# A hybrid attention and pooling layer on eight cores: activations in halves, the next rows normed in the merge, a third filler bank, a reordered beginning and casts on GpSimd

**Profile.** How to read it: one execution, slowest core, us unless ns; L and a number is a source line. 1 busy time by engine, 2 the same in 40 slices (tenths; PEclk the granted TensorE clock), 3 DMA queues, 4 the chain that set the end, 5 groups by cost and what they waited for, 6 DMA issues and landing times.

```text
span 2561.3 us, 36718 instructions; the slowest of 8 cores (2538.8 to 2561.3 us)
## 1 busy us (share of the span) xinstructions
PE 2031.6 (79%) x11784; PEld 1029.1 (40%) x11784; DVE 977.0 (38%) x1909; ACT 1163.7 (45%) x1565; POOL 603.7 (24%) x894
## 2 busy tenths in 40 slices
PE   2589898898885599954568988888988865599995
PEld 1344444444442244422234444444454432244442
DVE  2344454454432221113343544543545423222234
ACT  2156666666664311112213666665666644221122
POOL 2021122323113332310002223232333223322210
PEclk9699999999997799977779999999999998799998
DMA  9222412413322133353324346254454443125115
GB/s 158 64 42 42 57 27 42 54 32 46 52 34 33 18 41 34 34 98 131 127 95 68 49 57 72 46 68 52 58 64 59 63 59 33 17 49 53 17 53 194
DMA packets 325217, 153.37 MB, mean 60 GB/s; under 512 B 240300, under 2 KB 311980, under 8 KB 325032
## 3 DMA queue, kind: packets, MB, share of 16 engines
q0 software_dynamic: 238208, 63.45, 26.0%
q1 hardware_dynamic: 86824, 87.57, 11.3%
HBM read 163.12 MB, written 51.30 MB: 84 GB/s over the span
## 4 chain that ended last, share of the span: by engine, by line
PE 63%; ACT 13%; issue 9%; DVE 6%; DMA 5%; POOL 4%; ACTq 0%; DVEq 0%; POOLq 0%; SPq 0%
PE psZ L984 10%; PE psP L833 9%; ACT AT L1050 8%; PE psP L843 6%; PE psZ L911 6%; PE psP L984 5%; PE psO L967 5%; PE psZ L940 4%; PE psZ L924 4%; PE psP L872 4%; POOL S L1281 3%; PE psO L984 2%; PE psZ L996 2%; DVE hn L1093 1%; DMA xt<-xp 1%
## 5 line engine op out<-in xcount | busy, mean ns | idle before, releaser
L1050 ACT ACTIVATE AT<-psZ 128x1024 bf16<-128x1024 f32 (+3 forms) x344 | 304.8, 886 | 492.2 <-PE psZ L940 454.4
L833 PE MATMUL psP<-hT,W 128*128 128x512 bf16 (+1 forms) x1792 | 426.2, 369 | 13.8 <-DVE ktokb L1115 5.7
L1173 DVE TENSOR_TENSOR acc<-acc,SP 128x512 bf16<-128x512 bf16 (+3 forms) x584 | 249.9, 428 | 441.2 <-ACT SP L1045 412.6
L1038 ACT ACTIVATE E<-psZ 128x1024 f32<-128x1024 f32 (+3 forms) x344 | 303.4, 882 | 57.5 <-PE psZ L914 33.9
L1045 ACT ACTIVATE SP<-E 128x1024 bf16<-128x1024 f32 (+3 forms) x344 | 313.6, 912 | 0.2
L911 PE MATMUL psZ<-qT,kT 128*128 128x512 bf16 (+3 forms) x640 | 180.8, 353 | 139.5 <-ACT AT L1050 139.0
L843 PE MATMUL psP<-W,hT 128*128 128x256 bf16 x2048 | 265.2, 275 | 2.4 <-DVE qT L1101 1.7
L833 PEld LDWEIGHTS psP<-hT,W 128*128 128x128 bf16 x1792 | 161.9, 101 | 194.5 <-issue 52.7
L843 PEld LDWEIGHTS psP<-W,hT 128*128 128x128 bf16 x2048 | 199.5, 99 | 60.2 <-issue 9.0
L1222 POOL DMA_DIRECT2D W<-w_in x128 | 113.7, 906 | 458.9 <-PE psP L833 312.4
L940 PE MATMUL psZ<-acc,negones 128*128 128x512 bf16 (+3 forms) x576 | 165.1, 354 | 50.6 <-DVE acc L1173 48.5
(11 more groups left out here) (145 smaller groups left out, 2735.5 us busy)
## 6 DMA issues: line engine op xcount, KB each, us to landing
W<-w_in POOLq DMA_DIRECT2D x128, 256.0 KB, 7.3
xt<-xp SPq DMA_DIRECT2D x32, 512.0 KB, 6.5
k_p<-kvst SPq DMA_DIRECT2D x128, 128.0 KB, 1.9
v_p<-kvst SPq DMA_DIRECT2D x128, 128.0 KB, 2.3
o<-xp SPq DMA_DIRECT2D x32, 512.0 KB, 4.0
y_p<-o SPq DMA_DIRECT2D x32, 512.0 KB, 2.9
...
```

Source lines behind the costliest of these rows:

```text
L833: ins = e.matmul(ps[u.b][:, 0:p.wd], lhsT=W[p.u.slot][:, kc, col, :], rhs=hT[:, kc, p.t0:p.t0 + p.wd], start=kc == 0, stop=kc == KC - 1)
L1038: e.activation(out=E[i % 2][0:K, a:b], in_=psZ[z.b // 2][0:K, a:b], func=AF.Exp).then_inc(s_e, 1)
L1050: e.activation(out=ATb[0:K, a:b], in_=psZ[z.b // 2][0:K, a:b], func=AF.Exp).then_inc(free[z.b], 1)
L1173: e.tensor_tensor(out=un["out"][0:K, a0:a0 + n], in0=un["in"][0:K, a0:a0 + n], in1=sp[0:K, off:off + n], op=ALU.add).then_inc(s_acc, 1)
```

**Timings so far.**

| | us |
|---|---|
| time, median of 3 runs | 2565.04 (2562.71 to 2727.39) |
| the profiled execution's own time | 2563.13 |
| span of its slowest core (core 5) | 2561.3 |
| PE busy in the span | 2031.6 (79%) |
| ACT busy | 1163.7 (45%) |
| DVE busy | 977.0 (38%) |
| POOL busy | 603.7 (24%) |

**Reference program.**

```python
h = rmsnorm(x, norm_g)
q, k, v, ga, u, gb, mg = split(h @ w_in)            # 8 heads x 128 for q, k, v, ga
z = q @ k.T / sqrt(128)                             # per head; key s < query t only
log_beta = log_sigmoid(z)
log_1m = where(mask, log_beta - z, 0)               # = -softplus(z)
after = reverse_cumsum(log_1m) - log_1m             # sum over the keys between s and t
att = where(mask, exp(log_beta + after), 0) @ v
# pooling: group g (256 channels) has a trailing mean over 2, 4, 8 or 16 rows
p = (trailing_mean(u, 2 ** (g + 1)) - u) @ w_pool[g] * pool_scale
m = sigmoid(mg_a) * ((att * silu(ga)) @ w_br_a) + sigmoid(mg_b) * ((p * silu(gb)) @ w_br_b)
y = rmsnorm(x + m @ w_out, final_g)
# outputs: y, and k, v and the last 15 rows of u, for the prompts and the sample
```

**Change tried.**

1. **Halves.** Where a pair is wider than 512, SP and AT are each issued as two activations of up to 512 columns, with a signal of their own. B is ordered by half (sum within the block, then carry, for the first half, then for the second) and signals twice; scores and C wait for each half-bank by itself. `run_pe` before AT spends 0.8 of a pair's filler share.
2. **The norm of sequence 1 moves into the merge of sequence 0.** x is loaded twice: once for 17 squares on ACT, one each in merge steps 2 to 18, then one logarithm and one exponential over all rows' factors, then again for the products on DVE. The last 8 merge steps go by row chunk, and after a chunk's last step two tiles are transposed per step into its place in hT. The last tile is turned in the out stage, which has six o buffers in GBT's place; its first loads wait for the end of the merge.
3. **Banks.** psT goes; psP has three banks, shared by fillers and all transposes.
4. **Beginning.** x tiles are the first loads on SP (four, then the gain, then the others after the first weight unit), in 11 buffers; pool_scale, w_pool and weight units 1 and 2 come later; hT is copied by ACT in sequence 0; the constant part of POOL has a semaphore for a drain; the spool rows are loaded and turned here.
5. **Casts.** DVE makes one copy of a key/value group (to kvst); POOL casts kvst to ktokb and vtok. Keys' transposes wait for the cast, and DVE's copy waits for the cast of two groups earlier.
6. **Pool groups** go in reverse (four levels first, one level last), in sequence 0 one head later; the combine step and the matmuls are delayed behind the next u group.

The core of the diff (plan first: pool halves, fillers, merge, out stage, beginning):

```diff
+NXS = 11
+NXL = 3
+NO = 6
...
-HALVES = {0: [0], 1: [1], 2: [2], 3: [3], 4: [4], 5: [5], 6: [], 7: [6, 7]}
+HALVES = [{0: [], 1: [0], 2: [1], 3: [2], 4: [3], 5: [4], 6: [5], 7: [6, 7]},
+          {0: [0], 1: [1], 2: [2], 3: [3], 4: [4], 5: [5], 6: [], 7: [6, 7]}]
...
+        g = 3 - half // 2
...
-                    late = [("bg", 0.65, pbf)]
-                else:
-                    out.append(late + pieces + sums)
-                    out.append([("bg", 0.65, pbf)])
+                out.append(late + pieces + sums)
+                late = [("bg", 0.65, pbf)]
+                out += zps
+                zps = []
...
+        for half in HALVES[min(s, 1)][h]:
...
-            run_pe(total * (k + 0.5) / nh)
+            run_pe(total * (k + 0.8) / nh)
```

```diff
+            if xin1 and i == 0:
+                for _ in range(NXL):
+                    plan_xin(nxt, xin1.pop(0), first_mt)
+            elif squares:
+                for _ in range(1 if NQ > 2 else 2):
+                    if squares:
+                        plan_square(squares.pop(0)[0])
+                    if xin1:
+                        plan_xin(nxt, xin1.pop(0), first_mt)
+            elif not factors:
+                for (r, a, b) in ((DS, 0, 1), (128, 1, len(tiles))) if tiles[0] == TT else ((128, 0, len(tiles)),):
+                    add("nrs", s=nxt, n=tick("factor"), rows=r, x=dict(sq=count["square"], a=a, b=b))
...
+                    plan_norm(norms.pop(0)[0])
+                    plan_xin(nxt, xin2.pop(0), first_mt)
+            elif norm_q:
+                for _ in range(2):
+                    t = norm_q[0].tt if norm_q else TT + 1
+                    if t == TT or (t < TT and done.get(7, 0) > t // 4):
+                        plan_turn(all_bank())
+                        if norms:
+                            plan_norm(norms.pop(0)[0])
+                        if xin2:
+                            plan_xin(nxt, xin2.pop(0), first_mt)
+        return norms, xin2
...
+        for k in range(NO - 2):
             add("xload", x=outs[k])
```

```diff
+    load_next(0)
+    add("consts")
...
+            plan_xin(s, order[0], 0)
+            add("gload", s=s, x=dict(mt=0))
+            for k in range(1, NXS):
+                plan_xin(s, order[k], 0, 0 if k < 4 else 64)
+                if k == 3:
+                    add("sload")
+            add("seq", s=s, x=dict(out=None))
...
+                plan_turn()
+                if k == 12:
+                    load_next(1)
+                    plan[-1].x = dict(hn=k, use=None)
```

And on the engines: B on PE, SP and AT on ACT, the copy of keys and values on DVE, the casts on POOL, the x loads of the out stage on SP:

```diff
                     sp = SPb[i % 2]
-                    w.wait_ge(s_sp, i + 1)
                     for c0 in range(0, x["n1"], 512):
+                        w.wait_ge(s_sp, x["lw"] - (1 if c0 + 512 < x["n1"] else 0))
                         a, b = max(c0, x["n0"]), min(c0 + 512, x["n1"])
                         ins = e.matmul(zt[0:K, a:b], lhsT=negtri[0:K, 0:K], rhs=sp[0:K, a:b], start=False, stop=True,
                                        skip_group_check=True)
-                    for un in x["units"]:
...
+                        ins.then_inc(s_logw, 1)
```

```diff
                         w.wait_ge(s_acc, pair_acc[i - 2])
                     w.wait_ge(s_e, i + 1)
-                    e.activation(out=SPb[i % 2][0:K, a:b], in_=E[i % 2][0:K, a:b], func=AF.Ln, bias=1.0).then_inc(s_sp, 1)
+                    c = min(b, 512)
+                    e.activation(out=SPb[i % 2][0:K, a:c], in_=E[i % 2][0:K, a:c], func=AF.Ln, bias=1.0).then_inc(s_sp, 1)
+                    if b > 512:
...
-                    w.wait_ge(s_logw, i + 1)
+                    w.wait_ge(s_logw, x["lw"] - (1 if b > 512 else 0))
                     w.wait_ge(s_av, i)
-                    e.activation(out=ATb[0:K, a:b], in_=psZ[z.b // 2][0:K, a:b], func=AF.Exp).then_inc(free[z.b], 1)
+                    c = min(b, 512)
+                    e.activation(out=ATb[0:K, a:c], in_=psZ[z.b // 2][0:K, a:c], func=AF.Exp).then_inc(free[z.b], 1)
+                    if b > 512:
+                        w.wait_ge(s_logw, x["lw"])
+                        e.activation(out=ATb[0:K, 512:b], in_=psZ[z.b // 2][0:K, 512:b], func=AF.Exp).then_inc(free[z.b2], 1)
```

```diff
                     w.wait_ge(s_kv[sl], 32 * (p.n // 2))
+                    w.wait_ge(s_kvb, x["kvb"])
                     w.wait_ge(full[u.b], u.f)
-                    e.tensor_copy(out=kvst[sl][:, :, :, :].rearrange("p j t c -> p t j c"), in_=pv)
-                    e.tensor_copy(out=vtok[p.h % 2][:, p.tt:p.tt + 2, :], in_=pv[:, :, 1, :])
-                    e.tensor_copy(out=ktokb[:, p.tt % 8:p.tt % 8 + 2, :], in_=pv[:, :, 0, :]).then_inc(free[u.b], 1)
+                    e.tensor_copy(out=kvst[sl][:, :, :, :].rearrange("p j t c -> p t j c"), in_=pv).then_inc(free[u.b], 1)
...
+                elif p.kind == "kv_ev":
+                    sl = p.n % 2
+                    w.wait_ge(free[p.use.b], p.use.k + 1)
+                    e.tensor_copy(out=ktokb[:, p.tt % 8:p.tt % 8 + 2, :], in_=kvst[sl][:, 0, :, :])
+                    e.tensor_copy(out=vtok[p.h % 2][:, p.tt:p.tt + 2, :], in_=kvst[sl][:, 1, :, :]).then_inc(s_kvb, 1)
...
+                    w.wait_ge(s_mt, x["mt"])
+                    w.wait_ge(s_yo[n % NO], 16 * (n // NO))
+                    e.dma_start(out=ob[n % NO][0:x["rows"], :], in_=x["src"]).then_inc(s_xo[n % NO], 16)
```

More of the change, by code:

```diff
@@ L347, in tr @@
         def tr():
-            hold["use"] = bank(7)
+            hold["use"] = pj_bank()
             add("kt", s=s, h=h, g=g, use=hold["use"], x=dict(src=ready[("v", s, h, 4 * g + 3)]))
@@ L393, in pool_groups, with pool @@
             for j in range(2):
-                pieces = group("u", s, 0, u, tc, t0, wd, ("u", s, g, tc, j), last=end and j == 1, j=j, p=p)
-                def pool(p=p, j=j):
+                pieces = group("u", s, 0, u, tc, t0, wd, ("u", s, g, tc, j), j=j, p=p)
+                def pool(p=p, j=j, end=end):
                     x = dict(p, u=ready[("u", s, g, p["tc"], j)], lev=count.get("lev", 0), nfix=count.get("fix", 0),
@@ L403, in pool @@
                     add("pool", s=s, g=g, j=j, x=x)
+                    if end and j == 1:
+                        load_next(u.slot)
                 def pbf(p=p, j=j):
@@ L424, in zpe @@
                     ready[("z", s)] = hold["use"]
-                out.append([("pe!", 0.45 if wd == 512 else 0.1, zp), ("ev", 0.75 if wd == 512 else 0.28, zpe)])
+                zps.append([("pe!", 0.45 if wd == 512 else 0.1, zp), ("ev", 0.75 if wd == 512 else 0.28, zpe)])
+        out.append(late)
+        out += zps
         return out
     def gate_groups(s, half):
-        g = half // 2
+        g = 3 - half // 2
         u = BU[(s, g)]
@@ L506, in a1 @@
                 chain["u"] = 0
-                add("zero", n=chain["n"], s=s)
+                add("zero", n=chain["n"], s=s, x=dict(hn=count["norm"]))
             p["chain"] = chain["n"]
@@ L610, in flush, with first_pool_weights @@
                     run_pe(state["spent"] + 0.3)
+        def first_pool_weights():
+            load_next(2)
+            plan[-1].x = dict(hn=count["norm"], use=PU[(s, 0)].last)
+            add("scales")
         lump(s, 0)
@@ L661, in plan_merge @@
             add("pout", s=s, n=tick("pout"), x=dict(uh=uh, dst=dst, bb=[all_bank(), all_bank()], pool=count["pool"]))
-        for j in range(8):
-            u = MU[(s, j)]
-            for (tc, t0, wd) in cl:
-                st = add("merge", s=s, j=j, u=u, tc=tc, t0=t0, wd=wd, n=tick("merge"),
-                         x=dict(bb=[all_bank() for _ in range(4)], gat=ready[("gat", s, tc)], z=ready[("z", s)]))
-                u.last = st.x["bb"][2]
-            load_next(u.slot)
-            if j == 0:
-                add("fgload", s=s, n=count["merge"])
+        nxt = s + 1 if s < LAST else None
@@ new lines, in plan_merge @@
+        steps = [(j, c) for j in range(6) for c in cl]
+        if nxt is None:
+            steps += [(j, c) for j in (6, 7) for c in cl]
+        else:
+            steps += [(j, c) for c in cl for j in (6, 7)]
+        tiles = [] if nxt is None else ([TT] if nxt == LAST else []) + list(range(TT))
+        squares = [(k, tt) for k, tt in enumerate(tiles)]
+        norms = [(k, tt) for k, tt in enumerate(tiles)]
+        xin1, xin2 = list(tiles), list(tiles)
+        first_mt = count.get("merge", 0) + 1
@@ L715, in run_pieces @@
             f()
-    for slot in range(3):
-        load_next(slot)
-        if slot == 0:
-            add("consts")
+    load_next(0)
+    add("consts")
     for s in range(NSEQ):
-        add("seq", s=s, x=dict(out=last_out.get("u")))
         prj = proj_groups(s, 0)
@@ L745, in build_nc @@
                 gi += 1
+            for half in range(2):
+                add("spool", half=half, use=pj_bank())
         else:
+            add("seq", s=s, x=dict(out=last_out["u"]))
             for it in prj:
                 run_pieces(it)
-        if s == LAST:
-            for half in range(2):
```

(5 more changed lines are left out.)

433 lines of the change are left out of this document (257 added, 176 removed).

**After the run.** Run time went down by 17.7%.

The changed kernel takes 2103.0 us in its profiled execution, 2113.8 in the median of its four runs: a ratio of 0.823 (95% interval 0.812 to 0.834) to the kernel before, and beside the later experiments once more 0.823 (0.821 to 0.825). The forecast was 2107, the range 2020 to 2240. The changed kernel is read on core 2 where no other core is named; between its cores the first E varies from 82.4 to 86.8 us and heads 0 to 6 of sequence 1 from 622 to 631, so a difference of a few us between two runs means nothing.

The account below looks back on a forecast made before the run. PE's chain ended last for 63%, so the prediction counted PE's holes by stage: −63 − 114 − 118 + 10 − 149 − 6 (waits for spool rows) − 16 = −456, from 2563 to 2107 us, range 2020 to 2240.

Parts of the forecast that it names:

- Beginning: Up to the first exponent E: x tiles loaded first and projections following each tile cut 142.9 us to 80, −63.
- 14 + 65: In the beginning: first tile ready for PE at about 14 us, then PE's own work of 65.0 us, say 80.
- Heads 0 to 6: Both sequences: halves and a filler share of 0.8 end the scores' waits for the second exponential AT, −114 (−50 to −143).
- ACT's price: Heads 0 to 6: two 512-wide activations take 1.19 for 1.02, 92 us more of ACT, lying beside PE's work.
- Casts: Casts moved from DVE to POOL, 0.61 us each, 156 us of POOL, covered and costed at nothing.
- rival B: Heads 0 to 6 keep their length because POOL's casts hold up DVE's adds on the shared port: 2221 us, chance 0.15.
- Last heads: Head 7, both sequences: a one-level group shortens POOL's chain of sums; with rests of 6 and 12 us, −118.
- Rival C: The last heads' stall only moves to the heads now holding the four-level group: 2225 us, half of it 2166; chance 0.09.
- Merge: Sequence 0: 17 turns of transposes at 0.59 on a full PE, +10 (+8 to +25); sign, a merge of 237 to 254.
- Out stage: Sequence 0: with the next norm moved into the merge, 66 us for 215, −149 (−130 to −155).
- last out stage: End of sequence 1: six buffers for three end DVE's waits for x rows, 75 us for 91, −16 (0 to −20).
- Rival D: DMA transfers pace the now dense out stages (43 us) and the beginning (20 us): 2170 us, chance 0.08.

Follow-up runs that it names:

- its experiment: The changed kernel with the eight loads of pool_scale issued first on SP again: 2107.5 us for 2097.3 on core 0.
- its two experiments: The changed kernel with the pool groups in the old order: ratio 0.843; the kernel before with nothing but the pool groups reversed: ratio 0.974, 2497 us.

**Why the prediction was right, step by step.**

The sum came within 4 us of the profiled time, and that is in part luck: single stages miss by up to 15 us, in both directions. (The good bounds, added up, are −529 and 2034, not −533 and 2030; nothing hangs on it.)

**Beginning (−63, measured −58): the step "14 + 65" failed.** x's first tile landed at 4.45 us, 18 us earlier than at 22.85 and not 10 to 12, and the first turn began at 10.43 and not 14. But then PE waited (us, times, longest):

```profile
PE psP L933 <- DVE hn L1236: 29.1, 11, 10.4
PE psP L944 <- ACT hT L1144: 4.1, 3, 1.4
PE psP L944 <- DMA W<-w_in: 1.7, 1, 1.7
```

The first projection starts at 26.07, when weight unit 0 has come in beside the first four tiles, and the later tiles come one by one. PE's work is 46.2 us, not 65.0: the gate group left and the granted clock is 0.94 for 0.86. 38.6 us of PE's holes stay. The stage came out near because too much work and too few holes cancelled. That the issue of pool_scale was on the path is shown (14 us in the mean by its experiment); how the other 44 are divided between buffers, weights and gate group is not.

**Heads 0 to 6 (−114, measured −128 beside the spool rows).** The mechanism was right, and undoing halves and share together gives back 107 us, close to the 114. The prediction did not see that the two cover the same wait: without halves the share alone is worth 47. The 21 us beyond 107 have a cause that no run shows; the third bank is a candidate. ACT's price was mis-sized: its busy time in heads 0 to 7 grew by 40 us, not 92, since two halves overlap: the second starts 0.49 after the first, and takes 0.59 (timeline above), 1.08 for 1.02.

**Casts (0, measured 0).** A cast took 0.40 us in the median, 0.46 in the mean, for 0.61 estimated:

```profile
L1416 POOL CAST ktokb<-kvst 128x256 bf16<-128x256 f32 x128 | 59.6, 466 | 409.3 <-DVE kvst L1266 409.0
```

The collision of rival B is there and does not matter here: adds take 436 ns in the mean, for 428 before and with the casts on DVE; that is 584 × 8 ns = 5 us in all and off the path, since twice the casts left the carry's wait at 12.4. Rival B fell as to the casts. But one sign that the prediction named did not come: PE's carry waits for adds more than before, 12.2 us and 18.4 for 5.2 and 4.5. It does so with the casts on DVE as well, so POOL is not the cause; with the share at 0.5 the waits are 10.9 and 5.6, so in sequence 1 it goes with the filler share. In sequence 0 the cause stays open. Another sign came weakly: key transposes wait 3.4 us for casts in sequence 1.

**Last heads (−118, measured −105).** The chain of sums was the main cause, as its two experiments show (60 us back when undone, 76 gained alone). It was not the only one, as the sum had it: the halves carry 14 us here too, and how the rest is divided between the delayed combine step and the banks was not tried. The waits for it that answer to the earlier trace rows, in head 7 of sequence 0 and 1:

```profile
DVE Pbf L1290 <- POOL S L1445: 7.5, 4, 2.1
...
DVE Pbf L1290 <- POOL S L1445: 8.4, 5, 2.0
```

The mis-sized term is the rest left behind: 21 and 30 us of PE's holes (20 and 26 on core 5, whose trace lacks no matmul), where 6 and 12 were taken. PE's own work was over-sized, 76 and 89 to 93 us for 84 and 96, with a granted clock of 0.91 and 0.92 for 0.80 and 0.82, so the two errors cancel in part. Rival C came true for 13 us.

**Merge (+10, measured +10).** The size was right, its make-up not: 16 turns at 0.45 are 7 us, where 17 at 0.59 were taken, and the rest is the last turn's wait of 2.65 for its product. The sign "237 to 254" missed (230.7), since the window of 229 us that it starts from is 8 us longer than the merge's own matmuls, 221.2. **Out stage (−149, measured −148) and last out stage (−16, measured −24).** The mechanism was right as far as the trace shows it: the transposes' waits went from 120.3 us to 2.6, and undoing the six buffers brought the waits for rows back. No run undoes the norm's move by itself. The ends of the last out stage were 8 us, not 15. Rival D did not bind, but is near: from 950 to 1015 all DMA engines are full at 252 GB/s while PE is busy 61 of 65 us:

```profile
950.00:1015.00 65.00, 61.06 (x290) 28.48 (x296) 37.95 (x48) 23.06 (x57) 3.34 (x5) 0.97 1.03 252
```
